# A hybrid attention and convolution step on eight cores: frames loaded once, index scores three per key unit, idle matmuls and early vector work rearranged

## The chip, the cores and the metric

The kernel runs on all eight cores of one Trainium2 chip, on two dies of four cores each. Every core runs the same program on its own part of the input, without any exchange between cores. The time is the device time of the slowest core in microseconds (us). A core has TensorE (PE, with its weight loads shown apart as PEld), VectorE (DVE), ScalarE (ACT), GpSimd (POOL), and SyncE (SP), which here issues all DMA transfers.

## What is computed

One layer of a streaming encoder, for a prompt of 1,024 frames and eight running streams with 16 new frames each. Cut to what matters:

```python
h = rmsnorm(x); q, k, v, iq, ik, iw, glu, ga, gc = split(h @ w_in)
q, k = rmsnorm(q), rmsnorm(k); ik = rmsnorm(ik)          # per head of 64
score = sum_h relu(iq_h . ik / 8) * iw_h                 # index scores, 8 heads
score = where(chunk(key) <= chunk(query), score, -1e30)
sel   = top_k(score, 256)                                # per query
p     = softmax(q . k[sel] / 8 + rel_bias)               # 8 heads, chosen keys alone
A     = (p @ v[sel]) @ w_attn_out
u     = glu_a * sigmoid(glu_b); c = causal_depthwise_conv31(u)
B     = silu(layernorm(c)) @ w_conv_out
x    += (sigmoid(ga) * A + sigmoid(gc) * B) @ w_out
x    += swiglu(rmsnorm(x))                               # hidden width 2816
```

Outputs are the new x, and the new keys, values, index keys and convolution state. All of it is in float32. A core owns 128 prompt frames as queries and one stream; it computes keys and values for up to 1,024 prompt frames itself.

## The kernel before, in words

Frames lie transposed in `x`: 128 partitions (of the 1,024 channels), 8 channel tiles `k`, T = 1040 frames per tile (1,024 prompt frames, 16 stream frames). A core's own frames with 30 frames of history are the last 174 columns, `ext`. They are loaded a second time, into `hown`, ahead of all else.

The program is a list of steps, `STEPS`, written out by `program()`; every engine walks through it in this order and does its part of each step. TensorE's steps in order:

- `warm_up`: 10 matmuls on constants (line 605); `norm_own`: the mean square of the own frames (line 612), from squares by ScalarE (line 990) and sums by VectorE (line 1144).
- 8 `glu` products (174 columns), 4 `iq` products (the index queries), `iw`, 4 query units (`unit` 0 to 3, 144 columns): all by `product` (line 588), each with a weight tile of 512 KB. A weight tile waits for a slot; 6 slots in turn.
- `unit` 4 to 6: index keys (three groups of some 348 frames); `unit` 7 to 18: keys, four pairs of heads by three groups. Each is 24 matmuls (lines 661 to 663): weights and frames are split into a high and a low part. The frames' high part is written by ScalarE (`x_tile(k)`: a square, line 945, and the high part, line 946), the low part by VectorE (`x_low(k)`: the running sum of squares, line 1179, and the low part, line 1181). After each unit comes the mean square of the unit before (`ms`, line 678), an inverse root on ScalarE (lines 979, 980) and the scaling on VectorE (`unit_done`, lines 1225 and 1230), which also gives the PSUM bank back. Units use three banks in turn, so unit 4 waits for `unit_done(1)`.
- `norm` after unit 4: mean squares of all frames (line 621, 627).
- `score` 0 to 7: index scores of one head, 4 matmuls (line 697), two heads behind each of the units 8 to 11; ScalarE's relu (line 1053) and VectorE's weighted sum (line 1356) follow. `score_s`, `heads_s`: the stream's scores.
- `value` 0 to 7 and `value_s` (lines 726 to 728), then the attention: `logits` p (line 753), `turn` p (transposes, line 773), `pv` (line 788), with 16 `gate` products (line 588) between them as filler.
- `conv_sum`, `conv_var` (line 819), `attn_out`, `conv_out`, `out` (line 588), the gated FFN (line 832) and its down product (line 845).

The 256 best keys of a prompt query are found by bits: 32 rounds of counting over the scores (`search`, line 1268, VectorE, 1,024 columns), then `exclude(0)` (lines 1306 to 1313) turns the scores into a mask. The stream's own search runs on ScalarE (`stream_search`, lines 1021 to 1023) in two halves of 16 rounds; between them VectorE makes the lower keys (`low_keys`, lines 1296 to 1299), ahead of its bit 8 (`LOW_AT`). VectorE does two of its 32 rounds after each `ms` step once the scores are complete, the rest while TensorE computes values. Behind `exclude(0)` it makes the stream's values (lines 1413, 1414) out of PSUM, and then the first biased logits (`biased`, line 1374).

VectorE also does half of the depthwise convolution, 62 taps (`convolve`, line 1161), as filler, and splits the index queries (lines 1198, 1133, 1204) behind `norm`.

SP issues transfers in program order on one queue: own frames, then weight tiles in the order of `LOADS`, with a frame tile behind each load whose rank stands in `X_BEHIND`, then the key weights `w_kv`. A DMA that has to wait for a slot holds up all that is behind it.

## Time and profile before

| | us |
|---|---|
| median of three runs | 433.08 (432.43 to 458.6) |
| the profiled execution | 432.5 |
| its span on the slowest core, core 3 | 430.7 (the other seven: 428.1 to 430.1) |
| TensorE busy in it | 409.9 |
| VectorE, ScalarE, GpSimd busy | 237.4, 178.0, 91.2 |
| mean granted clock of core 3, of core 2 | 0.988, 1.000 |

One profiled execution stands behind all rows, on core 3. Times count from the span's first instruction. A line number is that of the kernel before. "Waits" rows say which engine and line stood idle, and whose work ended the idle time last; "issue" is time for which the profile shows no cause. A granted clock of 1.00 is 2.4 GHz and one of 0.50 is 1.2 GHz.

### The profile page before, as it was taken

The page shows a single profiled execution, that of the slowest core. Times are in us where ns is not written, and L with a number is a line of the kernel's source. Part 1 is how long each engine was busy: PE and PEld are TensorE (multiplying, and loading weights), DVE is VectorE, ACT ScalarE, POOL GpSimd, SP SyncE. Part 2 cuts the span into 40 slices and gives each one's busy share as a digit, 9 for nine tenths or more (in the row PEclk, how much of TensorE's full clock was granted, in tenths as well). Part 3 has the DMA queues.
Part 4 walks back from the last instruction along what each step waited for, and adds up shares of the span by engine and source line. Part 5 has one row for each costly group of instructions (what it writes and reads, how often), then busy time and mean ns, then how long its engine had stood idle before and what let it go on. Part 6 is the DMA issues. An engine that isn't in the chain of part 4 may idle for free.

```text
span 430.7 us, 7384 instructions; the slowest of 8 cores (428.1 to 430.7 us)
## 1 busy us (share of the span) xinstructions
PE 409.9 (95%) x2891; PEld 376.6 (87%) x2891; DVE 237.4 (55%) x518; ACT 178.0 (41%) x349; POOL 91.2 (21%) x164
## 2 busy tenths in 40 slices
PE   5899799899999899998999998999999999999997
PEld 4899689798889788876887787999999999999997
DVE  2476969996699898899759552434222222220000
ACT  2555625546339699799752447501200000000000
POOL 1010003203357888843511200000000000000000
PEclk9799999989999999999999999999999999999999
DMA  7999944410300200108999950778878788775782
GB/s 186 308 316 327 338 146 168 126 49 2 97 22 29 98 2 0 49 2 248 326 344 272 165 197 0 242 246 261 275 266 261 270 278 263 274 230 183 269 283 75
DMA packets 28489, 80.69 MB, mean 187 GB/s; under 512 B 4400, under 2 KB 10648, under 8 KB 28200
## 3 DMA queue, kind: packets, MB, share of 16 engines
q1 hardware_dynamic: 28456, 80.23, 59.2%
q8 instruction: 23, 0.38, 0.3%
q14 instruction: 10, 0.08, 0.1%
HBM read 77.31 MB, written 2.91 MB: 186 GB/s over the span
## 4 chain that ended last, share of the span: by engine, by line
PE 68%; DVE 18%; ACT 7%; DMA 4%; issue 2%; SPq 0%; DVEq 0%; ACTq 0%
PE ps L832 20%; PE ps L588 18%; PE ps L845 10%; DMA buf<-in_x 4%; DVE buf L1268 4%; ACT buf L1021 3%; PE ps L661 3%; PE ps L662 3%; PE ps L663 3%; PE ps L753 2%; DVE buf L1133 2%; PE ps L697 2%; PE ps L788 1%; PE ps L678 1%; PE ps L773 1%
## 5 line engine op out<-in xcount | busy, mean ns | idle before, releaser
L588 PEld LDWEIGHTS ps<-buf,buf 128*128 128x128 f32 x768 | 101.1, 192 | 13.3 <-issue 10.3
L588 PE MATMUL ps<-buf,buf 128*128 128x144 f32 (+1 forms) x768 | 103.0, 294 | 7.6 <-DVE buf L1414 1.8
L832 PE MATMUL ps<-buf,buf 128*128 128x144 f32 x704 | 86.6, 286 | 0.0
L832 PEld LDWEIGHTS ps<-buf,buf 128*128 128x128 f32 x704 | 86.4, 190 | 0.0
L1268 DVE TENSOR_SCALAR_CACHE_REDUCE buf<-buf,buf 128x1024 uint8<-128x1024 f32 (+1 forms) x34 | 43.4, 1277 | 0.9
L845 PE MATMUL ps<-buf,buf 128*128 128x144 f32 x352 | 43.3, 286 | 0.0
L845 PEld LDWEIGHTS ps<-buf,buf 128*128 128x128 f32 x352 | 43.2, 190 | 0.0
L661 PE MATMUL ps<-buf,buf 128*128 128x346 f32 (+1 forms) x120 | 40.9, 341 | 0.9 <-DVE buf L1230 0.9
L1021 ACT ACTIVATE buf<-buf,buf 128x1040 uint8<-128x1040 f32 x32 | 37.0, 1156 | 5.7 <-DVE buf L1290 2.7
L662 PE MATMUL ps<-buf,buf 128*128 128x346 f32 (+1 forms) x120 | 38.8, 323 | 0.0
L663 PE MATMUL ps<-buf,buf 128*128 128x346 f32 (+1 forms) x120 | 38.8, 323 | 0.0
L1124 ACT ACTIVATE buf<-buf 128x144 f32<-128x144 f32 x22 | 7.1, 323 | 73.8 <-DVE buf L1475 73.8
L1515 POOL TENSOR_TENSOR buf<-buf,buf 128x174 f32<-128x174 f32 x60 | 33.1, 552 | 5.0
L1514 POOL TENSOR_SCALAR buf<-buf,buf 128x174 f32<-128x174 f32 x60 | 31.3, 522 | 4.4
L726 PE MATMUL ps<-buf,buf 128*128 128x512 f32 x64 | 25.5, 398 | 1.1 <-ACT buf L980 1.1
L1478 DVE TENSOR_TENSOR buf<-ps,buf 128x144 f32<-128x144 f32 x22 | 6.8, 307 | 35.5 <-PE ps L832 35.5
L727 PE MATMUL ps<-buf,buf 128*128 128x512 f32 x64 | 25.4, 397 | 0.0
L661 PEld LDWEIGHTS ps<-buf,buf 128*128 128x128 f32 x120 | 22.9, 191 | 2.5 <-issue 1.7
L728 PE MATMUL ps<-buf,buf 128*128 128x512 f32 x64 | 25.1, 392 | 0.0
L1484 DVE TENSOR_TENSOR buf<-ps,buf 128x144 f32<-128x144 f32 x8 | 2.5, 307 | 40.3 <-PE ps L845 40.3
L662 PEld LDWEIGHTS ps<-buf,buf 128*128 128x128 f32 x120 | 22.9, 191 | 0.9
L1528 POOL TENSOR_TENSOR buf<-buf,buf 128x346 f32<-128x346 f32 (+1 forms) x15 | 14.4, 957 | 43.5 <-ACT buf L964 43.4
(172 smaller groups left out, 551.9 us busy)
## 6 DMA issues: line engine op xcount, KB each, us to landing
buf<-in_w_main SPq DMA_DIRECT2D x92, 512.0 KB, 5.0
buf<-in_w_down SPq DMA_DIRECT2D x16, 512.0 KB, 5.3
buf<-in_w_kv SPq DMA_DIRECT2D x9, 512.0 KB, 11.8
buf<-in_x SPq DMA_DIRECT2D x8, 520.0 KB, 11.0
buf<-in_w_down SPq DMA_DIRECT2D x8, 384.0 KB, 4.1
buf<-in_cache_k SPq DMA_DIRECT2D x1, 2048.0 KB, 18.1
buf<-in_cache_v SPq DMA_DIRECT2D x1, 2048.0 KB, 21.2
bias_scr<-buf SPq DMA_DIRECT2D x1, 1536.0 KB, 6.1
```

The costliest lines, as they stand in the source:

```text
L588: l = mm(dst, w[:, k0 + k], v, start=k == 0, stop=k == len(src) - 1)
L661: mm(dst, hi[:, k], hhi[:, k, r], start=k == 0, stop=False)
L662: mm(dst, hi[:, k], hlo[:, k, r], start=False, stop=False)
L663: l = mm(dst, lo[:, k], hhi[:, k, r], start=False, stop=k == KD - 1)
L726: mm(dst, hhi[:, k, r], kvhi[:, s, k], start=k == 0, stop=False)
L727: mm(dst, hhi[:, k, r], kvlo[:, s, k], start=False, stop=False)
L832: l = mm(dst, tile(step)[:, k], h2[:, k], start=k == 0, stop=k == KD - 1)
L845: l = mm(dst, tile(step, i)[:, k - k0], hid[:, k], start=k == 0, stop=k == FT - 1)
L1021: ch.link(ac(hit_stream, keys, ACT.Sign, bias=half_thr, accum_out=half_sum))
L1268: ch.link(ve.tensor_scalar(hit, sc, t, None, op, ALU.add, accum_out=n))
L1514: ch.link(gp.tensor_scalar(tap, src, w, 0.0, ALU.mult, ALU.add))
L1515: l = gp.tensor_tensor(acc[:, j], tap, acc[:, j], ALU.add)
```

## The change

**Loads.** The own frames are loaded into their place in `x` (5 channel tiles, then 3), and the later frame loads bring only the other 866 columns. The frame tiles move to other ranks between the weight tiles, the last one behind all 16.

**Start.** 17 warm-up matmuls in place of 10, and 4 and 6 more behind the two halves of `norm_own`. ScalarE copies the high index queries (before: VectorE) and the swapped low ones; it does the first key-weight split ahead of the queries' squares. VectorE scales the first query unit ahead of the last frame tile, and the second one behind it. Fewer convolution taps run early.

**Scores.** Three heads per key unit in place of two; heads 0, 3 and 6 are issued in the middle of units 8, 9 and 10. All later steps of the scores and the search come one unit earlier.

**Search and values.** `low_keys` comes ahead of bit 6 in place of 8. ScalarE copies both PSUM parts of the stream's values, which frees the bank; VectorE goes from `exclude(0)` directly to the first biased logits and adds the stream's values after that. `value` 0 to 2 use three banks, as the units do.

**Ends.** `attn_out` 0, `conv_out` 0 and `out` 0 wait for their inputs one by one. A gate product moves from the first logits to behind `conv_var`. ScalarE loads the logarithm's table behind the last exponentials.

```diff
-WARM_UP = 10
-LOW_AT = 8
+WARM_UP = 17
+KEEP_AWAKE = (4, 6)
+LOW_AT = 6
...
-X_BEHIND = (1, 3, 5, 7, 9, 11, 12, 13)
+X_BEHIND = (1, 2, 3, 5, 8, 11, 13, 15)
+EARLY_TAPS = 2
+X_PARTS = ((0, 5), (5, 8))
...
+INSIDE = (0, 3, 6)
...
+        i = u - U_K - 1
+        if 3 * i in INSIDE:
+            s.append(("score", 3 * i))
         s.append(("unit", u))
         if u:
             s.append(("ms", u - 1))
-        i = u - U_K - 1
-        if 0 <= i < H // 2:
-            s += [("score", 2 * i), ("score", 2 * i + 1)]
-        if i == H // 2:
+        s += [("score", h) for h in (3 * i + 1, 3 * i + 2) if 0 <= h < H and i >= 0]
+        if i == 3:
             s.append(("score_s", 0))
-        if i == H // 2 + 1:
+        if i == 4:
             s.append(("heads_s", 0))
...
-            s += [next(gates) for _ in range(3 if i == 0 else 2 if i < 5 else 1)]
+            s += [next(gates) for _ in range(2 if i < 5 else 1)]
...
-            s.append(("conv_var", 0))
+            s += [("conv_var", 0), next(gates)]
...
-        ring = RING - 1 if s[0] in ("unit", "ms") else RING
+        ring = RING - 1 if s[0] in ("unit", "ms") or s in [("value", t) for t in range(3)] else RING
...
-            "value_s": ("v_s_made", 1), "glu_b": ("sig_made", i + 1), "glu_a": ("a_made", i + 1),
+            "value_s": ("v_s_high", 2), "glu_b": ("sig_made", i + 1), "glu_a": ("a_made", i + 1),
...
-                    sp.dma_start(x[:, k], A["x"][:, k]).then_inc(S(f"x_in{k}"), 16)
+                    sp.dma_start(x[:, k, 0:T - EXT], A["x"][:, k, 0:T - EXT]).then_inc(S(f"x_in{k}"), 16)
...
-                l.then_inc(S("own_ms_made"), 1)
+                    if e:
+                        l.then_inc(S("own_ms_made"), 1)
+                    idle_work(KEEP_AWAKE[e])
...
+                    h = 3 * (u - U_K - 1)
+                    if k == KD // 2 and h in INSIDE:
+                        head_score(h)
...
+            split_high(0)
             squares(0)
-            x_tile(7)
             squares(1)
             unit_root(0)
-            split_high(0)
+            x_tile(7)
             squares(2)
             unit_root(1)
+            act.wait_ge(S("iq_made"), 3 * HP)
+            for e in range(2):
+                for to in (e, 1 - e):
+                    ac(iq_high[half(to), :, e], iq[half(e)], ACT.Copy).then_inc(S("iq_split"), 1)
...
-                    stream_search(2 + i % 2)
+                    stream_search(3 if i in (2, 5) else 2)
                 elif kind == "value_s":
                     ac(vn[0:QS, KD], done(step)[0:QS], ACT.Copy).then_inc(S("v_s_high"), 1)
+                    ac(v_s_low[0:QS], done(step)[2 * QS:3 * QS], ACT.Copy).then_inc(S("v_s_high"), 1)
...
-                        stream_search(1)
+                        stream_search(2 if i < 2 else 1)
...
-            x_low(7)
-            split_low(0)
-            for c in range(HP - 1):
-                unit_done(c)
-            convolve(4)
+            split_low(0)
+            unit_done(0)
+            convolve(4)
+            x_low(7)
+            unit_done(1)
+            unit_done(2)
+            convolve(6)
...
-                        convolve(TAPS)
+                        convolve(TAPS if i == U_K else 3 if i < U_K else EARLY_TAPS)
...
                     biased(i)
+                    if i == 0:
+                        stream_values_made()
```

Where the order changes, at three places. First SP's queue, from the thirteenth weight tile (query unit 0) to the first small load; `buf_100` is `x`, `buf_103` the key weights, `buf_125` to `buf_128` weight slots. Before:

```order
L464 DMA buf_125<-in_w_main 128x1024
L494 DMA buf_100<-in_x 128x1040
L464 DMA buf_126<-in_w_main 128x1024
L494 DMA buf_100<-in_x 128x1040
L484 DMA buf_103<-in_w_kv 128x1024
L464 DMA buf_127<-in_w_main 128x1024
L464 DMA buf_128<-in_w_main 128x1024
L502 DMA buf_112<-in_rel_bias 32x8
```

And of the change:

```order
L472 DMA buf_125<-in_w_main 128x1024
L472 DMA buf_126<-in_w_main 128x1024
L502 DMA buf_100<-in_x 128x866
L492 DMA buf_103<-in_w_kv 128x1024
L472 DMA buf_127<-in_w_main 128x1024
L472 DMA buf_128<-in_w_main 128x1024
L502 DMA buf_100<-in_x 128x866
L510 DMA buf_112<-in_rel_bias 32x8
```

The last frame tile has moved behind the first key weights and the last two weight tiles.

Second VectorE around that last frame tile; `buf_108` is the sum of squares, `buf_101` the low part of the frames, `buf_104` the low part of the key weights, `buf_55` and `buf_57` the scaled queries (two rows of each per half of a unit). Before:

```order
L1179 TENSOR_TENSOR buf_108<-buf_108,buf_67 128x1040
L1181 SCALAR_TENSOR_TENSOR buf_101<-buf_100,buf_53,buf_102 128x1040
L1133 TENSOR_TENSOR buf_104<-buf_103,buf_105 128x1024
L1225 SCALAR_TENSOR_TENSOR buf_55<-ps,buf_91,buf_76 64x128
L1225 SCALAR_TENSOR_TENSOR buf_57<-ps,buf_91,buf_76 64x16
```

And of the change, from the split of the key weights to unit 1:

```order
L1156 TENSOR_TENSOR buf_104<-buf_103,buf_105 128x1024
L1246 SCALAR_TENSOR_TENSOR buf_55<-ps,buf_91,buf_76 64x128
L1246 SCALAR_TENSOR_TENSOR buf_57<-ps,buf_91,buf_76 64x16
L1246 SCALAR_TENSOR_TENSOR buf_55<-ps,buf_91,buf_76 64x128
L1246 SCALAR_TENSOR_TENSOR buf_57<-ps,buf_91,buf_76 64x16
L1184 SCALAR_TENSOR_TENSOR buf_98<-buf_97,buf_53,buf_98 128x174 x4
L1207 SCALAR_TENSOR_TENSOR buf_101<-buf_100,buf_53,buf_102 128x1040
L1202 TENSOR_TENSOR buf_108<-buf_108,buf_67 128x1040
L1246 SCALAR_TENSOR_TENSOR buf_55<-ps,buf_91,buf_77 64x128
L1246 SCALAR_TENSOR_TENSOR buf_57<-ps,buf_91,buf_77 64x16
```

Unit 0's scaling and four taps stand ahead of the last frame tile's low part now, its sum of squares behind the low part, and unit 1's scaling behind both.

Third VectorE at the end of the search; `buf_64` holds the scores, `buf_61` the stream's values, `buf_144` the first biased logits. Before:

```order
L1310 SCALAR_TENSOR_TENSOR buf_64<-buf_64,buf_81,buf_123 128x1024
L1313 SCALAR_TENSOR_TENSOR buf_64<-buf_64,buf_121 128x1024
L1413 TENSOR_TENSOR buf_61<-ps,buf_61 16x512
L1414 TENSOR_SCALAR buf_61<-buf_61,buf_89 16x512
L1374 ISA buf_144,buf_94<-ps,buf_64 128x768
```

And of the change:

```order
L1333 SCALAR_TENSOR_TENSOR buf_64<-buf_64,buf_81,buf_123 128x1024
L1336 SCALAR_TENSOR_TENSOR buf_64<-buf_64,buf_121 128x1024
L1397 ISA buf_144,buf_94<-ps,buf_64 128x768
L1397 ISA buf_94 128x1
L1397 ISA buf_144,buf_93<-ps,buf_141,buf_94 128x256
L1397 ISA buf_93 128x1
L1438 TENSOR_TENSOR buf_61<-buf_151,buf_61 16x512
L1439 TENSOR_SCALAR buf_61<-buf_61,buf_89 16x512
```

The stream's values stand behind the first biased logits now and read SBUF (`buf_151`), no longer PSUM.

## Rows read from the trace of the kernel before

**Rows 1.** The page, part 1: busy us, share of the span, instructions.
```profile
PE 409.9 (95%) x2891; PEld 376.6 (87%) x2891; DVE 237.4 (55%) x518; ACT 178.0 (41%) x349; POOL 91.2 (21%) x164
```
**Rows 2.** Waits, whole span: who waited for whom, us in total, times, longest.
```profile
PE ps L612 <- DVE buf L1144: 3.7, 2, 3.1
...
DVE buf L1296 <- ACT buf L1023: 2.2, 1, 2.2
...
PE ps L697 <- DVE buf L1133: 1.9, 1, 1.9
...
PE ps L588 <- DVE buf L1414: 1.8, 1, 1.8
...
PE ps L588 <- DMA buf<-in_w_main: 1.6, 1, 1.6
...
PE ps L726 <- ACT buf L980: 1.1, 1, 1.1
...
PE ps L588 <- issue: 1.0, 1, 1.0
PE ps L588 <- DVE buf L1225: 0.9, 1, 0.9
...
PE ps L819 <- ACT buf L1103: 0.9, 1, 0.9
...
PE ps L588 <- DVE buf L1456: 0.7, 1, 0.7
```
**Rows 3.** Windows: stretch, busy us of PE, PEld, DVE, ACT, POOL; clock, DMA, GB/s.
```profile
10.00:15.00 5.00, 3.38 (x10) 2.96 (x11) 2.73 (x12) 1.78 (x4) 0.00 (x0) 0.50 0.96 270
...
40.00:50.00 10.00, 8.40 (x66) 7.31 (x65) 7.89 (x13) 7.47 (x11) 0.00 (x0) 1.00 1.00 341
...
80.00:90.00 10.00, 8.12 (x37) 6.99 (x36) 9.90 (x23) 4.41 (x6) 0.92 (x1) 0.83 0.02 7
```
**Rows 4.** Chain that ended last, 34 to 55 us: start us, us, what.
```profile
34.22 12.70 DMA buf<-in_x
46.94 1.07 ACT buf L945
48.01 1.05 ACT buf L946
...
52.06 0.40 DVE buf L1225 x2
...
53.15 2.20 PE ps L588 x16
```
**Rows 5.** The page, part 6: issues of frames, KB each, us to landing.
```profile
buf<-in_x SPq DMA_DIRECT2D x8, 520.0 KB, 11.0
...
buf<-in_x SPq DMA_DIRECT2D x2, 348.0 KB, 5.8
```
**Rows 6.** Timeline of VectorE, 48 to 82 us: start us, us, engine, line, operation.
```profile
48.04 1.24 DVE L1179 TENSOR_TENSOR buf<-buf,buf 128x1040 f32<-128x1040 f32 x1 [0.60 <-ACT buf L945]
...
49.20 1.29 DVE L1181 SCALAR_TENSOR_TENSOR buf<-buf,buf,buf 128x1040 fp32r<-128x1040 f32 x1
...
66.46 2.51 DVE L1198 CAST buf<-buf 64x512 fp32r<-64x512 f32 x4
...
71.07 0.88 DVE L1204 CAST buf<-buf 64x512 fp32r<-64x512 f32 x2
...
80.09 1.63 DVE L1161 SCALAR_TENSOR_TENSOR buf<-buf,buf,buf 128x174 f32<-128x174 f32 x5
```
**Rows 7.** Chain that ended last, end of the search: start us, us, what.
```profile
173.12 0.70 DVE buf L1296
...
183.12 1.30 DVE buf L1268 x2
184.82 1.30 DVE buf L1268 x2
...
200.50 0.69 DVE buf L1413
```

More of the change, by code:

```diff
@@ L342, in build @@
         ct_ = place(CT * OWN, o_own).rearrange("p (j t) -> p j t", j=CT)
-        rsc = place(EXT, o_own + CT * OWN)
         o_rs = [room(348) for _ in range(2)]
+        rsc = place(EXT, o_rs[0])
         rs = [place(348, o) for o in o_rs]
@@ L414, in build @@
         o += 2 * NP
+        v_s_low = place(AW, o)
         p_new = place(P, o_iqz + P)
@@ L487, in _ @@
             sp.dma_start(cols, A["cols"]).then_inc(S("cols_in"), 16)
-            for e in range(2):
-                sp.dma_start(hown[:, tiles_of(e)], A["x"][:, tiles_of(e), ext]).then_inc(S(f"xext_in{e}"), 16)
+            for e, (k0, k1) in enumerate(X_PARTS):
+                sp.dma_start(x[:, k0:k1, ext], A["x"][:, k0:k1, ext]).then_inc(S(f"xext_in{e}"), 16)
             for r, n in enumerate(LOADS[:C_GATE]):
@@ L579, in tile, with product @@
                 return wt[slot_of(TILE[step][i])]
-            def product(step, src, n=OWN, k0=0, ready=None):
+            def product(step, src, n=OWN, k0=0, ready=None, each=1):
                 dst = begin(step)[:, 0:n]
@@ L586, in product @@
                     if ready:
-                        pe.wait_ge(S(ready), k + 1)
+                        pe.wait_ge(S(ready), each * (k + 1))
                     l = mm(dst, w[:, k0 + k], v, start=k == 0, stop=k == len(src) - 1)
@@ L603, in warm_up, with idle_work @@
                 pe.wait_ge(S("ones_made"), 3)
-                for _ in range(WARM_UP):
+                idle_work(WARM_UP)
+            def idle_work(n):
+                for _ in range(n):
                     mm(bank(6, P), ones_d, ones_c)
@@ L868, in _ @@
                 elif kind == "score":
-                    head_score(i)
+                    if i not in INSIDE:
+                        head_score(i)
                 elif kind == "score_s":
@@ L900, in _ @@
                 elif kind == "conv_out":
-                    if i == 0:
-                        pe.wait_ge(S("c_made"), 2 * CT)
-                    product(step, [ct_[:, j] for j in range(CT)], k0=CT * (i % 2))
+                    product(step, [ct_[:, j] for j in range(CT)], k0=CT * (i % 2), ready=None if i else "c_made", each=2)
                 elif kind == "attn_out":
@@ L906, in _ @@
                         pe.wait_ge(S("attn_s"), 2)
-                        pe.wait_ge(S("attn_made"), HP)
-                    product(step, [attn[:, c] for c in range(HP)], k0=HP * (i % 2))
+                    product(step, [attn[:, c] for c in range(HP)], k0=HP * (i % 2), ready=None if i else "attn_made")
                 elif kind == "out":
-                    if i == 0:
-                        pe.wait_ge(S("merged"), KD)
-                    product(step, [merged[:, k] for k in range(KD)])
+                    product(step, [merged[:, k] for k in range(KD)], ready=None if i else "merged")
                 elif kind == "ms2":
@@ L986, in _ @@
             roots_and_exps()
-            for e in range(2):
+            for e, (k0, k1) in enumerate(X_PARTS):
                 act.wait_ge(S(f"xext_in{e}"), 16)
-                ac(esq[:, tiles_of(e)], hown[:, tiles_of(e)], ACT.Square).then_inc(S("esq_made"), 1)
+                ac(esq[:, k0:k1], x[:, k0:k1, ext], ACT.Square).then_inc(S("esq_made"), 1)
             act.wait_ge(S("own_ms_made"), 1)
@@ L1048, in _ @@
                         ac(vscale[r, c], vscale[r, c], ACT.Exp, scale=-0.5).then_inc(S("vscale_made"), 1)
+                    act.wait_ge(S("iq_split"), 6)
+                    for e in range(2):
+                        ac(iq_low[half(1 - e), :, e], iq_low[half(e), :, e].bitcast(F32), ACT.Copy).then_inc(S("iq_split"), 1)
                 elif kind == "score":
@@ L1141, in _ @@
             ve.memset(ones_c, 1.0 / CH).then_inc(S("ones_made"), 1)
-            for e in range(2):
+            for e, (k0, k1) in enumerate(X_PARTS):
                 dve.wait_ge(S("esq_made"), e + 1)
-                ve.tensor_reduce(esum[:, e], esq[:, tiles_of(e)].rearrange("p k t -> p t k"), AX.X, ALU.add)\
+                ve.tensor_reduce(esum[:, e], esq[:, k0:k1].rearrange("p k t -> p t k"), AX.X, ALU.add)\
                     .then_inc(S("esq_summed"), 1)
@@ L1182, in x_low @@
                     .then_inc(S("h_split"), 1)
+                if k == KD - 1:
+                    add_squares()
             def index_query(c):
@@ L1193, in split_index_queries @@
             def split_index_queries():
-                dve.wait_ge(S("iq_made"), 3 * HP)
-                for e in range(2):
-                    for to in (e, 1 - e):
-                        ve.tensor_copy(iq_high[half(to), :, e], iq[half(e)]).then_inc(S("iq_split"), 1)
                 dve.wait_ge(S("iq_split"), 4)
@@ L1201, in split_index_queries @@
                     low(iq_low[half(e), :, e], iq[half(e)], iq_high[half(e), :, e]).then_inc(S("iq_split"), 1)
-                dve.wait_ge(S("iq_split"), 6)
-                for e in range(2):
-                    ve.tensor_copy(iq_low[half(1 - e), :, e], iq_low[half(e), :, e].bitcast(F32)).then_inc(S("iq_split"), 1)
             def split_index_keys(g):
@@ L1409, in sum_squares, with stream_values_made @@
                 ve.tensor_tensor(sq2[:, 0], sq2[:, 0], sq2[:, k], ALU.add).then_inc(S("sq2_summed"), 1)
-            v, src = vn[0:QS, KD], done(("value_s", 0))
-            dve.wait_ge(S("v_s_high"), 1)
-            ch.link(ve.tensor_tensor(v, src[2 * QS:3 * QS], v, ALU.add))
-            ve.tensor_scalar(v, v, vscale[0:QS, KD:KD + 1], None, ALU.mult).then_inc(S("v_s_made"), 1)
+            def stream_values_made():
+                v = vn[0:QS, KD]
+                dve.wait_ge(S("v_s_high"), 2)
+                ch.link(ve.tensor_tensor(v, v_s_low[0:QS], v, ALU.add))
+                ve.tensor_scalar(v, v, vscale[0:QS, KD:KD + 1], None, ALU.mult).then_inc(S("v_s_made"), 1)
             for step in STEPS:
```

8 lines of the change are left out of this document (6 added, 2 removed).

## The prediction, made before the change had been run

> **What bounds the kernel now.** I read the page's busy times first: TensorE works 409.9 of 430.7 us [rows 1]. A change that takes no matmul away can win only from the 20.8 us left, or from time at half clock, where TensorE counts as busy. Second the waits [rows 2]: all but the last line is short and single, so each one is a place in the program that can be looked up. Third the windows, for the clock: half rate at 10 to 15 us, and a mean of 0.83 at 80 to 90 us, behind the wait of 1.9 us for VectorE's split of the index keys (L1133); 0.83 over 10 us is 1.7 us lost [rows 2, 3]. Fourth the chain of work that ended last, to learn which of the waits at the start counts: it runs through the last frame tile (landed at 34.22 + 12.70 = 46.92), ScalarE's square and high part (1.07, 1.05), VectorE's scaling of unit 0 (L1225), and TensorE's product of unit 3 (53.15 to 55.35), after which unit 4 starts [rows 4]. So the start is set by transfers. At 40 to 50 us the queues are full, 341 GB/s at a DMA share of 1.00 [rows 3].
>
> **The change part by part.** All sums are against the profiled execution, 432.5 (the median is 0.6 above).
>
> (a) *Start.* Frames were 8 × 520 + 2 × 348 = 4,856 KB [rows 5]; now they are 696 + 8 × 866/1040 × 520 = 4,160 KB, 696 KB less. But the last frame tile now stands behind the first key weights and two weight tiles, 3 × 512 = 1,536 KB. Net 840 KB more ahead of it, 2.5 us at 341 GB/s: it lands at 49.4. Bounds: 51.4, if the 696 KB buy nothing (its packets are as many, only shorter); 48.4, if the queues go somewhat faster in the emptier first 20 us, an estimate from the spread of 270 to 341 GB/s [rows 3]. From landing to unit 4 took 55.35 − 46.92 = 8.4 us. Now: square and high part 2.1 [rows 4], low part 1.3, sum of squares 1.2 [rows 6], scaling of unit 1 about 1.0 (52.06 to 53.15 for unit 0 [rows 4]), hand-overs 0.2: 5.8. ScalarE's inverse root of unit 1 lies beside the low part, since it stands directly behind the high part. Unit 4 starts at 55.2: **−0.1** (−1.1 to +2.0).
>
> What the warm-up and keep-awake matmuls and the earlier own frames give lies ahead of a chain that ends with the last frame tile; the 3.7 us wait of L612 is not on it. The value is nothing, as long as the frames land last. ScalarE's four new index-query copies cost about 0.6 each (VectorE: 2.51 for four [rows 6]), 2.5 us, behind the root of unit 1 and beside VectorE's 3.5 us of low part, sum and scaling; only the squares of unit 3 are queued behind them, whose bank is wanted two units later. The two low copies go the same way behind `norm`.
>
> (b) *A hole ahead of unit 4.* Unit 3's product ended at 55.35. The waits of 1.6 (a weight tile) and 0.9 (L1225, the scaling of unit 0) ahead of it fall away, as the last weight tiles have one frame tile less ahead and unit 0 is scaled earlier: it ends at 52.8, and at 51.1 if the half rate at the start is shorter as well (1.7 less, taken from the other fall of the clock) [rows 2 to 4]. TensorE then idles 2.4 to 4.1 us, longer than the 1.9 after which the clock fell once. I take one such fall, **+1.7** (0 to +3.5, two such stretches). The Trainium skill, page "TensorE: Matmul & The Clock Gate", section "HAM oscillation — how this bites in real kernels", speaks against this part: an array that waits long enough for data goes back to half rate, and the work behind the wait starts cold. The window with 0.83 agrees; by the rule the sum stands as it is, without it 1.7 lower.
>
> (c) *Scores.* VectorE loses six copies (2.51 + 0.88) and one to three taps per unit (1.63 for five, 0.33 each) ahead of the split that head 0 waits for [rows 6]; on the other hand head 0 is asked for half a unit earlier, in the middle of unit 8 in place of behind it. The split is then bound by mean square, root and scaling of the unit before. I take a wait of 0.8 in place of 1.9: **−1.1** (0 to −1.9). With a shorter wait the clock need not fall behind it: **−1.7** (0 to −1.7). The taps come back later in the attention, where VectorE (55% busy [rows 1]) waits for TensorE.
>
> (d) *Values.* `value` 1 waits for a bank behind ScalarE's root (L980), 1.1 us [rows 2]. On three banks of its own it does not: **−1.1** (0 if the root is late for `value` 0 too).
>
> (e) *End of the search.* TensorE's gate product (L588) waits 1.8 us for L1414 [rows 2], the second of two operations that start at 200.50 behind `exclude(0)` [rows 7]. With 0.69 each, they end at about 201.9, so TensorE was ready at 200.0. ScalarE's copy frees that bank now. Next late would be the second logits, which want the first biased logits. The search starts a unit earlier, so two more rounds (1.70 apart [rows 7]) are done by the values: `exclude(0)` ends at 200.5 − 3.4 = 197.1; and the wait of L1296 for ScalarE (2.2 [rows 2]) shrinks as well, to 195.2 at best, if the lower keys asked for two bits earlier (bit 6) still find their half search ready. Plus 1.6 for the first biased logits (a pass of 1.30 over as many columns [rows 7] and two short sums, an estimate): 196.8 to 198.7. TensorE comes to the second logits at 200.0 − 1.1 (d) = 198.9; earlier parts move both. So no new wait, with 0.2 to 2.1 to spare: **−1.8** (0 if ScalarE's first half search is late). The stream's values, 1.4 us, now lie behind, under the gates.
>
> (f) *Ends.* `attn_out` 0 (L588) waits 1.0, the row of "issue" [rows 2], for its last head pair, whose copy stands on ScalarE behind the conv norm's table loads; with one wait per pair, three of four parts run inside it, and one table load is issued earlier: **−0.8** (−0.4 to −1.0). `out` 0 waits 0.7 for L1456 [rows 2]: **−0.7**. `conv_var`'s 0.9 (L819) stays: the moved gate is behind it.
>
> Sum: −0.1 + 1.7 − 1.1 − 1.7 − 1.1 − 1.8 − 0.8 − 0.7 = −5.6, **426.9**. All bounds at their best: −1.1 − 1.9 − 1.7 − 1.1 − 1.8 − 1.0 − 0.7 = −9.3, 423.2; all at their worst: +2.0 + 3.5 − 0.4 − 0.7 = +4.4, 436.9.
>
> **The rivals.**
>
> *A, faster.* The clock holds ahead of unit 4, because the hole is short on the slowest core or earlier idle work keeps it up, and the last frame tile is early: −1.0 in (a), 0 in (b), −1.5 in (c). For it: core 2, which runs the same program, has a mean granted clock of 1.000 over the whole span, so not every wait of this size costs the clock. Against it: the hole is longer than that wait. 426.9 − 0.9 − 1.7 − 0.4 = 423.9, down to 423.
>
> *B, given back.* The pieces of 866 columns move no faster in total than those of 1,040, so the last frame tile lands at 51.4 and unit 4 starts 2 us later; and the second logits take over a part of the gate's wait, 1.0, because the search gains only one round. For it: the queues are saturated, and the packets are as many. 426.9 + 2.1 + 1.0 = 430.0, with one more fall of the clock 431.7. This is also how it looks if "loaded once" does not do what it says.
>
> *C, slower than before.* One mechanism: behind the hole of 2.4 to 4.1 us the array stays at half rate through the index key units and the norm. Each us at half rate costs 0.5; the sum without (b) is −7.3, so it decides from 14.6 us of half rate on; 20 us would give 425.2 + 10 = 435. For it: at the start half rate holds over a whole row, 10 to 15 us, while TensorE is busy all of that row [rows 3]. Against it: behind the 1.9 us wait it lasted 3.4 us.
>
> **How the numbers follow.** The forecast's own case (424.4 to 429.5) has 0.56, A 0.24, B 0.16, C 0.04. The likeliest gives 427.0. To leave out no more than 2 in 10, the range takes the greater part of A and the lower part of B: 422.5 to 431.0; the forecast's own is 424.4 to 429.5. About 2% is what a measurement of this kernel can tell from no change: below 424.4 is faster, above 441.7 slower. A lies below but for a small part, and the lower edge of the forecast's own case adds a little: 0.25. Slower needs C with over 33 us of half rate: 0.02. The rest, 0.73, is within.
>
> **What would show it.** (a) The last frame tile lands at 49 to 50, the chain goes through its low part, its sum and unit 1's scaling, and unit 4 starts near 55; a landing at 48 is A, at 51 B. (b) TensorE idles 2 to 4 us ahead of unit 4, and the windows behind it show a clock under 1. (c) The wait of L697's successor is under 1 us, and the window behind it has a clock of 1.00. (d) The row "PE L726 <- ACT L980" is gone. (e) No wait of a gate for the stream's values, and none of the second logits on the first biased logits. (f) The waits of L588 for L1456 and ahead of `attn_out` are under 0.3. The prediction is wrong if unit 4 starts before 53 or after 58, if the time from unit 4 to the end falls by less than 4 or more than 10 us, or if half rate lasts longer than 5 us behind the hole.

## The result, and the profile after

| | before | changed |
|---|---|---|
| runs of the first comparison that enter the ratio, us | 432.43, 433.08 | 427.78, 428.07 |
| ratio, 95% interval | | 0.9888 (0.9846 to 0.9931) |
| second comparison, median, us | 433.46 (10 runs, 431.89 to 496.69) | 428.47 (5 runs, 427.77 to 429.18) |
| ratio there, 95% interval | | 0.9888 (0.9867 to 0.9910) |
| span of the slowest core in the profile, us | 430.7 | 426.0 |

The median of the four first runs of the changed kernel is 445.42 us, outside the range of the prediction (422.5 to 431.0), because in three of them (444.89 to 445.99), as in two of the four runs before (446.94 and 458.6), in single later ones and in all of the first four experiments (where the kernel before itself took 458.87), whole stretches were granted a lower clock, with either kernel, for which the prediction has no term; such runs are left out of the ratios. What the change itself does is 0.9888 of the time before: 1.1% faster, "the same" by the bound of 2%, and 428.2 on the scale of 433.08, where 427.0 was forecast.

The page of the changed kernel, part 1. TensorE is busy longer than in [rows 1], by the added idle matmuls at the start, in a shorter span:

```profile
PE 413.4 (97%) x2925; PEld 382.0 (90%) x2925; DVE 235.0 (55%) x512; ACT 180.9 (42%) x356; POOL 94.1 (22%) x164
```

TensorE's waits in the changed kernel, core 2, its slowest (who waits, for whom, us in total, times, longest; L678 is a unit's first matmul, L714 an index score, L836 the conv norm, L790 a transpose):

```profile
PE ps L678 <- issue: 2.3, 1, 2.3
...
PE ps L714 <- DVE buf L1156: 1.0, 1, 1.0
PE ps L836 <- ACT buf L1126: 0.9, 1, 0.9
PE ps L790 <- issue: 0.7, 1, 0.7
PE ps L678 <- DVE buf L1251: 0.6, 1, 0.6
...
PE ps L596 <- DVE buf L1475: 0.2, 1, 0.2
```

Against [rows 2] six rows are gone on this core: 1.8 for the stream's values, 1.6 for a weight tile, 0.9 for the scaling of unit 0, 1.1 of `value` 1, 1.0 of `attn_out` and 0.7 of `out`. The first scores wait 1.0 in place of 1.9. Two rows are new: a small one of 0.2 (L596 behind L1475), and the longest behind the first products, as unit 4 waits 2.3 us. The windows of the same core answer to [rows 3] (columns as there):

```profile
40.00:50.00 10.00, 10.00 (x81) 9.14 (x80) 8.34 (x16) 5.18 (x7) 0.00 (x0) 1.00 1.00 293
55.00:65.00 10.00, 8.23 (x37) 7.36 (x37) 6.15 (x21) 4.20 (x10) 0.00 (x0) 0.83 0.35 127
80.00:90.00 10.00, 8.98 (x48) 7.78 (x47) 8.04 (x14) 6.40 (x10) 2.03 (x2) 1.00 0.27 97
```

The clock of 0.83 stands at 55 to 65 us now, behind the new wait; in [rows 3], on core 3, it stood at 80 to 90 us. On core 5, which has the same wait, it did not fall:

```profile
55.00:65.00 10.00, 9.75 (x59) 8.64 (x60) 7.73 (x23) 2.76 (x7) 0.00 (x0) 1.00 0.23 82
```

How the new wait comes about is read on core 5, first in the chain of work (start us, us, what):

```profile
38.27 11.19 DMA buf<-in_x
...
49.48 1.07 ACT buf L958
50.55 1.05 ACT buf L959
51.60 0.17 ACT buf L977
51.77 0.28 ACT buf L992
...
52.08 0.33 ACT buf L993
...
52.45 0.51 PE ps L695 x2
52.97 2.28 issue
55.25 0.40 PE ps L678
```

and then in VectorE's timeline (start us, us, engine, line, operation):

```profile
51.63 1.30 DVE L1207 SCALAR_TENSOR_TENSOR buf<-buf,buf,buf 128x1040 fp32r<-128x1040 f32 x1 [0.23 <-ACT buf L959]
52.85 1.23 DVE L1202 TENSOR_TENSOR buf<-buf,buf 128x1040 f32<-128x1040 f32 x1
54.12 1.03 DVE L1246 SCALAR_TENSOR_TENSOR buf<-ps,buf,buf 64x128 f32<-64x128 f32 x4
```

The last frame tile lands at 49.46. ScalarE makes its square and high part, then the root of unit 1 (L992, L993), which lets TensorE do the mean square of unit 2 (L695). VectorE meanwhile does the tile's low part (L1207), its sum of squares (L1202) and only then the scaling of unit 1 (L1246), which gives unit 4 its bank at 55.2. Root and low part start from the same point, so TensorE idles 2.3 us behind L695 on every core, whatever came before.

Last, VectorE at the end of the search, core 2 (answers to [rows 7]; L1336 writes the mask, L1397 the first biased logits, L1438 and L1439 the stream's values):

```profile
194.60 1.23 DVE L1336 SCALAR_TENSOR_TENSOR buf<-buf,buf 128x1024 f32<-128x1024 f32 x1
195.97 0.96 DVE L1397 CUSTOM_DVE_ANT_0 buf<-ps,buf 128x768 f32<-128x768 f32 x1
...
196.97 0.48 DVE L1397 CUSTOM_DVE_ANT_0 buf<-ps,buf,buf 128x256 f32<-128x256 f32 x1
...
197.38 0.78 DVE L1438 TENSOR_TENSOR buf<-buf,buf 16x512 f32<-16x512 f32 x1
198.19 0.83 DVE L1439 TENSOR_SCALAR buf<-buf,buf 16x512 f32<-16x512 f32 x1
```

The mask is ready at 195.8, the first biased logits at 197.5, and TensorE comes to the second logits at 198.8: no wait, with 1.3 us to spare.

### The profile page after: what moved, and what is told of

It reads as the page before. It is cut to its first block, busy times and chain, and to the rows that moved or that the text cites. A ratio compares the mean times of both kernels' runs of the same rounds, so it can differ in the third digit from the quotient of the medians.

```text
span 426.0 us, 7452 instructions; the slowest of 8 cores (422.9 to 426.0 us)
## 1 busy us (share of the span) xinstructions
PE 413.4 (97%) x2925; PEld 382.0 (90%) x2925; DVE 235.0 (55%) x512; ACT 180.9 (42%) x356; POOL 94.1 (22%) x164
## 2 busy tenths in 40 slices
DMA packets 28489, 79.98 MB, mean 188 GB/s; under 512 B 4400, under 2 KB 10648, under 8 KB 28200
## 4 chain that ended last, share of the span: by engine, by line
PE 83%; DVE 10%; ACT 3%; issue 2%; DMA 2%; SPq 0%; DVEq 0%; ACTq 0%
PE ps L596 20%; PE ps L849 20%; PE ps L862 10%; PE ps L744 4%; PE ps L745 3%; PE ps L743 3%; PE ps L678 3%; PE ps L680 3%; PE ps L679 3%; PE ps L770 3%; PE ps L714 2%; DVE buf L1156 2%; DMA buf<-in_x 2%; PE ps L695 2%; PE ps L790 1%
## 5 line engine op out<-in xcount | busy, mean ns | idle before, releaser
L596 PEld LDWEIGHTS ps<-buf,buf 128*128 128x128 f32 x768 | 99.4, 190 | 4.8 <-issue 4.6
L596 PE MATMUL ps<-buf,buf 128*128 128x144 f32 (+1 forms) x768 | 100.8, 290 | 0.2 <-DVE buf L1475 0.2
L678 PE MATMUL ps<-buf,buf 128*128 128x346 f32 (+1 forms) x120 | 41.6, 346 | 2.9 <-issue 2.3
L862 PEld LDWEIGHTS ps<-buf,buf 128*128 128x128 f32 x352 | 43.2, 190 | 0.0
L680 PE MATMUL ps<-buf,buf 128*128 128x346 f32 (+1 forms) x120 | 39.2, 327 | 0.0
L679 PE MATMUL ps<-buf,buf 128*128 128x346 f32 (+1 forms) x120 | 39.2, 326 | 0.0
L678 PEld LDWEIGHTS ps<-buf,buf 128*128 128x128 f32 x120 | 23.2, 193 | 4.7 <-issue 3.6
L743 PE MATMUL ps<-buf,buf 128*128 128x512 f32 x64 | 25.6, 400 | 0.0
L1555 POOL TENSOR_TENSOR buf<-buf,buf 128x346 f32<-128x346 f32 (+1 forms) x15 | 15.5, 1033 | 39.9 <-ACT buf L977 39.7
## 6 DMA issues: line engine op xcount, KB each, us to landing
buf<-in_cache_k SPq DMA_DIRECT2D x1, 2048.0 KB, 16.1
```

What stands on the lines that cost most here:

```text
L596: l = mm(dst, w[:, k0 + k], v, start=k == 0, stop=k == len(src) - 1)
L678: mm(dst, hi[:, k], hhi[:, k, r], start=k == 0, stop=False)
L679: mm(dst, hi[:, k], hlo[:, k, r], start=False, stop=False)
L680: l = mm(dst, lo[:, k], hhi[:, k, r], start=False, stop=k == KD - 1)
L743: mm(dst, hhi[:, k, r], kvhi[:, s, k], start=k == 0, stop=False)
L862: l = mm(dst, tile(step, i)[:, k - k0], hid[:, k], start=k == 0, stop=k == FT - 1)
```

## The experiments

All edits are to the changed kernel; ratios are to the kernel before, and the changed kernel's own is 0.9888 (0.9867 to 0.9910). Two lengths help where the start differs: from unit 4's first matmul to the end of the span, and to the last `pv`. In the changed kernel the first is 369.2 us on the five cores with one stretch at half rate behind the wait, 370.4 on core 7, where the stretch is twice as long, and 367.7 on the two cores without one (before: 373.0 to 373.9, and 375.4 on core 3).

### The wait ahead of unit 4 filled with idle work

```diff
+                if u == U_IK:
+                    idle_work(15)
                 pe.wait_ge(S("kv_split"), n + 1)
```

> The changed kernel with 15 idle matmuls behind the mean square of query unit 2, where TensorE waits 2.3 us ahead of unit 4. They compute nothing that is used. Theory (the wait makes the clock fall): unit 4 starts where it did, 5.8 to 6.3 us behind the landing of the last frame tile, but the 3.6 us at half rate behind it, seen on six of eight cores, are gone, and the time from unit 4 to the end is 367.7 us on all cores, as on the two cores that kept the clock; 1.8 us less on the slowest core, about 424.2 of span where the changed kernel had 426.0. Rival (half rate has another cause, such as the load of the unit itself): the clock falls as before and the time stays within 0.3 us of the changed kernel.

> The changed kernel with 15 idle matmuls in the 2.3 us wait ahead of unit 4, once more, since FFN stretches at a lower clock covered its time in the first runs. There all cores took 203.6 to 203.8 us from unit 4's start to the last `pv`, where cores of the changed kernel with half rate behind the wait took 205.2. Theory: 1.7 us less than the changed kernel. Rival (the clock finds another place to fall, or the idle work itself is in the way): within 0.5 us of it.

In the first runs the cores 0 to 3 and 5 took 203.6 to 203.8 us from unit 4 to the last `pv`, without half rate in between, where the changed kernel took 205.2 with one stretch. In the second: 427.85 us, 0.9880 (0.9859 to 0.9901), beside 428.47 and 0.9888 for the changed kernel on the same chip. That is 0.6 us and not 1.7, and as the intervals overlap, the time alone shows no gain. Core 0 shows both halves of the reason. First TensorE's timeline, where L617 is the idle work and L680 unit 4, then a window:

```profile
52.51 3.51 PE L617 MATMUL ps<-buf,buf 128*128 128x128 f32 x30
55.78 0.40 PE L680 MATMUL ps<-buf,buf 128*128 128x348 f32 x1
```

```profile
55.00:65.00 10.00, 10.00 (x66) 8.86 (x65) 7.06 (x21) 2.49 (x6) 0.00 (x0) 1.00 0.12 47
```

The clock held, here and on all cores but one (core 4, which fell at 65.0 us, in another place and with TensorE busy in all of the 8 us before): 367.7 us from unit 4 to the end on seven cores, where two of eight had that with the wait. But 15 idle matmuls took 3.3 us, 1 us more than the hole, and unit 4 starts 6.6 us behind the last frame tile in place of 5.8. So the traces bear the theory out: the fall directly behind the wait goes with the wait, at a price of 369.2 − 367.7 = 1.5 us. The filler was too long, and gave half of that back.

### Unit 1 ahead of the last frame tile, first form

```diff
-            x_tile(7)
             squares(2)
             unit_root(1)
+            x_tile(7)
...
-            x_low(7)
             unit_done(1)
+            x_low(7)
             unit_done(2)
             convolve(6)
```

> The changed kernel with the inverse root of query unit 1 ahead of the last frame tile on ScalarE, and its scaling ahead of that tile's low part on VectorE; nothing is left out. Theory (the 2.3 us wait ahead of unit 4 is VectorE's order, as unit 4 needs unit 1's bank at once and the last frame tile only for its last 3 of 24 matmuls): unit 4 starts directly behind the mean square of unit 2, at 52.5 to 54.5, without an idle stretch of more than 0.4 us, the clock stays at full rate, and the slowest core gains 2.3 + 1.8 = 4.1 us: a span near 422, or 0.979 of the kernel before. Rival (the last frame tile is what bounds): the wait moves into unit 4, ahead of its last channel tile, and is about as long; then less than 1 us is gained.

459.44 us, where the kernel before took 458.87 on that chip and `hole_filled` 453.64: neither the theory nor the rival had foreseen that. Unit 4 did start at 52.2 on core 0, 2.9 us earlier than on core 0 of the changed kernel, and ran without a wait inside. The wait came behind it. Core 0, VectorE's timeline and TensorE's waits from 50 to 75 us (L606 is the bias product, L1281 writes the bias rows that it reads):

```profile
56.26 1.03 DVE L1246 SCALAR_TENSOR_TENSOR buf<-ps,buf,buf 64x128 f32<-64x128 f32 x4 [0.97 <-ACT buf L993]
57.32 1.95 DVE L1184 SCALAR_TENSOR_TENSOR buf<-buf,buf,buf 128x174 f32<-128x174 f32 x6
59.18 0.27 DVE L1281 TENSOR_TENSOR buf<-buf,buf 32x128 f32<-32x128 f32 x1
```

```profile
PE ps L606 <- issue: 2.8, 1, 2.8
```

An operation of 0.27 us stood behind unit 2's scaling and six taps, with which the changed kernel fills time that TensorE no longer left. And behind this wait the array stayed at half rate (windows of core 0, clock in the third column from the end):

```profile
60.00:65.00 5.00, 5.00 (x15) 3.27 (x14) 3.71 (x8) 0.00 (x0) 0.00 (x0) 0.50 0.00 0
65.00:70.00 5.00, 5.00 (x21) 4.49 (x22) 0.93 (x3) 0.35 (x2) 0.28 (x2) 0.50 0.00 0
```

From 58.4 to 72.1 on this core, 10 to 14 us on cores 0 to 3: what rival C feared of the change itself happened here, one wait later.

### The start reordered, second form

As above, and the copies of the index queries behind the root of unit 2, and:

```diff
-            unit_done(2)
-            convolve(6)
...
                              far_bias[0:NB].unsqueeze(2).to_broadcast([NB, H, REPS]), ALU.subtract).then_inc(S("relb_made"), 1)
+            unit_done(2)
+            convolve(6)
```

> The changed kernel with the root of query unit 1 ahead of the last frame tile on ScalarE and its scaling ahead of that tile's low part on VectorE, and, since the first form of this edit met a new wait of 2.8 us of the bias product for the bias rows that VectorE makes behind unit 2 and six taps, with those rows directly behind the last frame tile and the index-query copies behind the root of unit 2. Nothing is left out. Theory (both the hole of 2.3 us ahead of unit 4 and the half rate behind it are VectorE's and ScalarE's order): unit 4 starts within 0.4 us behind the mean square of unit 2, at 52.3 to 54.7; no wait over 0.5 us up to `norm`; no half rate between 50 and 80 us; on the slowest core 3 to 4 us less than the changed kernel. Rival (the last frame tile is the bound and a wait turns up in another place up to the index scores): less than 1 us.

425.11 us, 0.9819 (0.9798 to 0.9840), beside 0.9888 for the changed kernel: 0.0069 × 433.35 = 3.0 us less. TensorE between 50 and 65 us on core 0 (windows):

```profile
50.00:55.00 5.00, 5.00 (x37) 4.88 (x36) 4.17 (x10) 4.89 (x11) 0.00 (x0) 1.00 1.00 336
55.00:60.00 5.00, 5.00 (x31) 4.10 (x30) 4.81 (x17) 3.17 (x6) 0.00 (x0) 1.00 0.28 107
60.00:65.00 5.00, 5.00 (x34) 4.76 (x33) 4.94 (x12) 0.82 (x4) 1.69 (x4) 1.00 0.02 6
```

Busy throughout, at full rate. Unit 4 starts at 50.6 to 54.6, by core, where it was 55.1 to 56.8. The last frame tile was not what bound unit 4: three of its 24 matmuls need it, and they need it last. Part of the 4.1 us forecast for the first form was given back at the first scores, whose wait grew from 1.0 to 1.6 us on core 0 (row "PE ps L714 <- DVE buf L1156" of its waits), as the split of the index keys did not come earlier by as much. Half rate between 50 and 80 us, which was not expected, came on two cores at 62.7 to 66.2, with TensorE busy in all of the 8 us before.

### The frame tiles at their former ranks

```diff
-X_BEHIND = (1, 2, 3, 5, 8, 11, 13, 15)
+X_BEHIND = (1, 3, 5, 7, 9, 11, 12, 13)
```

> The changed kernel with the frame tiles at the ranks of the kernel before, in their short form of 866 columns. It separates the bytes from the place in the queue. Theory (696 KB less are worth 2.0 us at 341 GB/s): the last frame tile lands at 44.7 to 45.2 in place of 46.9, and the last two weight tiles 2 us earlier than in the kernel before, at 49.4. Rival (as many packets, so as long): it lands at 46.5 to 47. Unit 4 gains little by either, 0 to 0.7 us, since ScalarE comes to the last frame tile only behind the root of unit 0, at 49 to 51, and the hole ahead of unit 4 stays at 2.3 us.

The last frame tile landed at 43.2 to 45.7 us by core, the median 44.3; before the change it was 45.7 to 47.3, the median 46.6. Smaller tiles at the same ranks are worth 2.3 us there by one execution of each kernel, 2.0 were forecast: loading frames once does shorten the queue, though there are as many packets (28,489 on the pages of both kernels). The time, 454.06 us, beside 453.64 for `hole_filled` and 453.41 for `less_idle_work` on that chip, shows nothing that can be told apart, and the 2.3 us wait ahead of unit 4 is there on cores 0 to 5 (1.4 and 1.5 on the other two).

### Less idle work at the start

```diff
-WARM_UP = 17
-KEEP_AWAKE = (4, 6)
+WARM_UP = 10
+KEEP_AWAKE = (0, 0)
```

> The changed kernel with 10 warm-up matmuls in place of 17 and without the 4 and 6 behind the own frames' mean square. Theory (they are ahead of a chain that ends with the last frame tile): more half rate in the first 20 us, but unit 4 starts at 55.2 on most cores as now; no more than 0.5 us of difference on the slowest core. Rival (TensorE is what is late on the slowest cores, where it runs without a wait from 30 to 54 us): unit 4 starts up to 2 us later there, and the time is 1 to 2 us longer.

> The changed kernel with 10 warm-up matmuls in place of 17, without the 4 and 6 behind the own frames, once more. Theory 1 (the last frame tile's chain hides it): within 0.5 us of the changed kernel. Theory 2 (on the slowest cores TensorE is late after its half rate at the start, so that weight slots come free later, and with them the last frame tile's issue): the last frame tile lands over 1 us later on some cores, unit 4 starts as much later, and the time is 1 to 3 us longer.

The first run gave 453.41 us, the second 428.85, 0.9904 (0.9884 to 0.9923), beside 0.9888 for the changed kernel: 0.4 us, less than the intervals can tell apart. Half rate lasts longer at the start on five of eight cores (6.8 to 10.2 us, where it was 3.4 or none), but the last frame tile lands at 48.5 to 50.5, as in the changed kernel beside it (48.2 to 50.7). So the idle work is all but hidden by the chain of transfers, as forecast. Within this one execution the five cores with half rate at the start have the tile at 49.6 to 50.5 and the three without at 48.5 to 48.9, so that a part of theory 2 is not ruled out.

### The stream's values as before

```diff
-            "value_s": ("v_s_high", 2),
+            "value_s": ("v_s_made", 1),
...
+            ch.link(ve.tensor_tensor(v, src[2 * QS:3 * QS], v, ALU.add))
+            ve.tensor_scalar(v, v, vscale[0:QS, KD:KD + 1], None, ALU.mult).then_inc(S("v_s_made"), 1)
...
                     biased(i)
-                    if i == 0:
-                        stream_values_made()
```

> The changed kernel with the stream's values made as before: VectorE adds them out of PSUM directly behind the search, ahead of the first biased logits, and the bank is free after that. Theory 1 (the search's earlier end removed the wait of 1.8 us, as the mask was ready 3.0 us before the second logits were reached): the values take 1.5 us from 195.9 on, the first biased logits end at about 198.9, where TensorE comes to the second logits at 198.8: a wait of 0 to 0.4 us in all, no change of the time that can be measured. Theory 2 (the copy and the later place removed it): the wait of about 1.8 us is back and the time 1.8 us longer.

428.26 us, 0.9897 (0.9878 to 0.9916): the changed kernel's time. VectorE, core 3:

```profile
195.34 0.68 DVE L1435 TENSOR_TENSOR buf<-ps,buf 16x512 f32<-16x512 f32 x1
196.06 0.49 DVE L1436 TENSOR_SCALAR buf<-buf,buf 16x512 f32<-16x512 f32 x1
196.59 0.96 DVE L1396 CUSTOM_DVE_ANT_0 buf<-ps,buf 128x768 f32<-128x768 f32 x1
```

The values are done at 196.6, some 4 us ahead of the gate product that wants their bank, and the first biased logits end at 198.1, just ahead of the second logits. On core 3 none of TensorE's waits behind unit 4 is longer than in the changed kernel. With the rest of the change in place, the copy and the later place of the stream's values are worth nothing.

### Two score heads behind each unit

```diff
-INSIDE = (0, 3, 6)
+INSIDE = ()
...
+        if 0 <= i < H // 2:
+            s += [("score", 2 * i), ("score", 2 * i + 1)]
```

> The changed kernel with the index scores two heads behind each of the units 8 to 11 as before, none inside a unit, and ScalarE's own half searches as before. Theory 1 (the earlier scores start the search one unit earlier, which is two rounds): the mask is ready 3.4 us later than in the changed kernel, the first biased logits end at about 200.8, and TensorE waits some 2 us at the second logits. Theory 2 (the search ends when its 32 rounds end, whichever unit it starts behind, as VectorE also has more of other work): less than 0.5 us. The wait ahead of the first scores falls from 1.0 us to nearly nothing, as it is asked for half a unit later.

431.57 us, 0.9967 (0.9956 to 0.9979): 3.4 us (0.0079 × 433.35) of the changed kernel's 4.9 are gone. TensorE's waits, core 0 (L771 logits, L597 here a gate product behind ScalarE's copy of an earlier one, which stands behind the first exponentials):

```profile
PE ps L771 <- DVE buf L1398: 2.1, 1, 2.1
...
PE ps L597 <- ACT buf L1103: 1.3, 1, 1.3
```

The mask is ready at 199.15 there, and 2.1 us of wait stand at the second logits, as forecast; a further 1.3 follow on this core. The wait for the first scores is gone. So the three heads per unit, which start the search earlier (with the half searches on ScalarE that go with them), are what keeps the changed kernel free of a wait here.

One more edit bears on this place, and no run takes it back alone: the moved gate product. Before, three gate products stood between the first and the second logits, and the third was the one that waited (TensorE, core 3 of the kernel before; L753 logits):

```profile
195.94 4.08 PE L588 MATMUL ps<-buf,buf 128*128 128x144 f32 x32
201.86 2.20 PE L588 MATMUL ps<-buf,buf 128*128 128x144 f32 x16 [1.83 <-DVE buf L1414]
203.89 1.88 PE L753 MATMUL ps<-buf,buf 128*128 128x512 f32 x4
```

The change leaves two there, so nothing between the two logits wants the bank of the stream's values any more; the next product that does starts at 200.4 on core 2 of the changed kernel, behind the second logits. A third product would also have filled about 2.0 of the 2.1 us here, an estimate from 4.08 for two. With the gate left in its place, the copy might have done without the earlier search; that is not tested.

### One wait for all inputs, four banks

```diff
-s[0] in ("unit", "ms") or s in [("value", t) for t in range(3)]
+s[0] in ("unit", "ms")
...
+                        pe.wait_ge(S("attn_made"), HP)
...
+                        pe.wait_ge(S("c_made"), 2 * CT)
...
+                        pe.wait_ge(S("merged"), KD)
```

> The changed kernel with one wait each for all inputs of `attn_out` 0, `conv_out` 0 and `out` 0, and with `value` 0 to 2 on four banks as before. The three places lie apart and are read apart in the trace. Theory (each wait is its own): `value` 1 waits 1.1 us again, `out` 0 0.7 us; `attn_out` 0 up to 1.0 us, but less if the moved gate product and the earlier table load cover it. The time is 1.8 to 2.8 us longer. Rival (waits ahead of the search only shift work): the 1.1 us at `value` 1 come out of a later wait and only the 0.7 counts.

431.51 us, 0.9964 (0.9946 to 0.9981): 3.3 us (0.0076 × 433.35) slower than the changed kernel. TensorE's waits from 120 to 300 us, core 3 (L743 is a value tile's matmul; L596 behind L1488 is `out` 0, L596 behind "issue" `attn_out` 0):

```profile
PE ps L743 <- ACT buf L998: 1.1, 1, 1.1
...
PE ps L596 <- DVE buf L1488: 0.7, 1, 0.7
...
PE ps L596 <- issue: 0.4, 1, 0.4
```

1.1 + 0.7 + 0.4 = 2.2 are back in the three places. At `attn_out` 0 it is 0.4 and not 1.0, so the moved gate product and the earlier table load cover the other 0.6. The rest, 1.1 us, is not in these places. From unit 4 to the end the cores with one stretch at half rate took 371.6 to 371.7, 2.5 more than the 369.2 of the changed kernel, so that most of the rest lies ahead of unit 4 or in the clock: in the profiled run half rate came twice on the slowest core, 3, at 56.5 to 59.9 and again at 66.7 to 70.1, ahead of all that the edit touches.

### The changed kernel again, and a version beyond it

> The changed kernel itself, beside the others on one chip: 0.989 of the kernel before, as in its first runs; the 2.3 us wait ahead of unit 4 on all cores and half rate behind it on most.

428.47 us, 0.9888 (0.9867 to 0.9910). The wait of 2.3 us stands on all eight cores, half rate behind it on six; on three of these, the slowest core among them, it comes to twice 3.4 us by 69 us.

The version with the reordered start, and head 0 and the gate moved:

```diff
-                    if k == KD // 2 and h in INSIDE:
+                    if k == (KD // 2 if h else KD - 1) and h in INSIDE:
...
-            s += [("conv_var", 0), next(gates)]
+            s += [next(gates), ("conv_var", 0)]
```

> The reordered start, with two more edits: head 0 of the scores ahead of the last channel tile of unit 8 in place of its middle, and the moved gate product ahead of `conv_var` in place of behind it. Theory: the reordered start is worth 3.3 us to the changed kernel, the wait of 1.0 to 1.6 us ahead of head 0 goes, as its index keys are split 1.0 to 1.6 us later than the middle, and the 0.9 us wait of `conv_var` too; `attn_out` 0 may get 0.3 us of wait back. Together 5 us less than the changed kernel, a ratio of 0.977 to the kernel before. Rival (head 0 later only makes heads 1 and 2 wait for ScalarE's relu, and the conv norm is late for its own end): 3.3 us, as the reordered start alone.

422.69 us (421.92 to 423.00), 0.9755 (0.9735 to 0.9775): 5.8 us less than the changed kernel on the same chip. TensorE's waits on core 5, its slowest:

```profile
PE ps L790 <- issue: 0.7, 1, 0.7
PE ps L678 <- DVE buf L1251: 0.6, 1, 0.6
...
PE ps L714 <- DVE buf L1156: 0.2, 1, 0.2
```

The rows of 2.3, 1.0 and 0.9 are gone, and none of the 0.3 us feared at `attn_out` came. From unit 4 to the end it takes 366.2 to 366.9 us.

## Why the prediction was right or wrong

The sum of −5.6 us stood against a measured −4.7 of span, and 427.0 against 427.78 in the profiled run. That they lie so close is in part luck, as two steps failed.

The first is that the sum was made on core 3 alone, while the time is that of the slowest of eight cores; the term that this sized wrongly is the −1.7 in (c), for the half rate behind the first scores. In the trace of before, only core 3 has a clock under 1.00 at 80 to 90 us. Core 1, the second slowest, has the same wait of 1.9 us and kept its clock (window of core 1; columns as in [rows 3]):

```profile
80.00:90.00 10.00, 8.12 (x46) 7.24 (x45) 9.90 (x20) 5.11 (x7) 0.97 (x2) 1.00 0.11 44
```

Its span is 430.1, so with core 3's half rate gone the slowest core could gain 430.7 − 430.1 = 0.6 by this term, not 1.7. In the same way the start of one core stood for all in (a).

The second is the cause in (e): ScalarE's copy, to which the step gave the vanished wait, is worth nothing (428.26 without it).

By its steps:

- **(a) Start, −0.1: the landing and the chain right, the slowest core not.** The last frame tile landed at 49.3 to 49.7 on six cores (49.4 forecast) and unit 4 started 5.8 us later, at 55.1 to 55.5 (55.2 forecast). But on cores 3 and 2 the tile landed at 50.2 and 50.9 and unit 4 started at 56.5 and 56.8: +1.4 on core 2, which sets the time by 0.2 us ahead of core 7. Those two are the cores whose first product started last, at 16.1 and 16.4 us, with half rate up to 17. Whether weight slots and so the transfers came later by this is not shown: in `less_idle_work_2` a core whose first product started at 11.9 had the tile as late as 50.5. The bytes were priced rightly: 2.3 us measured with tiles at their old ranks, 2.0 worked out.
- **(b) The hole ahead of unit 4, +1.7: right on five cores, 1.5 measured.** The hole was 2.3 us (2.4 to 4.1 forecast), and the clock fell on six of eight cores. On core 7 half rate lasted 6.8 us (54.5 to 61.3) and cost 370.4 − 367.7 = 2.7; two of the signs by which the prediction called itself wrong, over 5 us of half rate and less than 4 us won from unit 4 to the end (373.0 to 370.4 there), came true on that core. The chain that ends the hole was the one worked out in (a). What the prediction did not ask is whether unit 4 needs that chain: it is VectorE's order behind the landing that makes it wait. With that order mended 3.0 us are won, nearly twice what the step charged. Of the Trainium skill's page "TensorE: Matmul & The Clock Gate", section "HAM oscillation — how this bites in real kernels", the rule that a long enough wait for data sends the array back to half rate agrees with these windows (0.83 behind the wait, 1.00 with it filled), on six of eight cores; the two others kept the clock with the same wait.
- **(c) Scores, −1.1 and −1.7: the first right, the second true of core 3 alone.** The wait is 1.0 in place of 1.9 (0.8 forecast), and no core has half rate behind it. But seven of eight had none there before, which leaves 0.6 of the 1.7, as above.
- **(d) Values, −1.1: right.** It comes back as 1.1 with four banks.
- **(e) End of the search, −1.8: the size right, the cause partly wrong.** The mask at 195.8 and the first biased logits at 197.5 lie in the intervals worked out, and the second logits come at 198.8 (198.9 forecast). But the step credited ScalarE's copy, which "frees that bank now". Taking the copy and the new order away costs nothing; taking the earlier search away costs 2.1 us at the second logits and up to 1.3 behind them. The step overlooked that behind the moved gate product nothing waits for that bank ahead of the second logits.
- **(f) Ends, −0.8 and −0.7: right to 0.2.** Both waits are gone, 1.0 and 0.7. Of the 1.0 at `attn_out`, the single waits won 0.4; the other 0.6 are put down to the moved gate and the table load by subtraction.

What was missed is small: the wait for a unit's bank behind the high keys fell from 0.9 to 0.6. Of the rivals, A asked for a clock that holds, which two cores had (spans of 422.9 and 423.2, where the slowest has 426.0); the slowest core decides, so it did not come. B's later landing came on two cores, 0.8 and 1.5 us behind the forecast. C did not come with the change, but with `unit1_first`.

## What to carry to other kernels

Where the slowest of eight cores sets the time, read each wait and each fall of the clock on all eight before it enters a sum: a loss that only the slowest core has is worth no more than its distance to the next. Ask of the first operation behind a wait which of its inputs it needs at once: unit 4 needed a free bank at once and the last frame tile only at the end, and the engine that made both did them in the other order, which cost more than any one wait that the change removed. When such a wait is taken away, look for the next thing that was hidden in it, down to operations of 0.27 us. And credit a vanished wait to an edit only when undoing that edit alone brings it back: here undoing the earlier search did, undoing the copy made for it did not, and the moved gate product was not undone alone.

## What was not expected of the hardware

The same wait of 2.3 us was followed by half rate on six cores and not on two, in one execution of one program. Each single stretch lasted 3.4 us and cost 1.5. Half rate also came without a wait: in the kernel before on core 7 at 63.7 us, in `start_reordered` on two cores at 62.7, and in `hole_filled_2` on core 4 at 65.0, each with TensorE busy in all of the 4 us before. What brings it there stays open. Behind the wait of 2.8 us in `unit1_first` it was 10 to 14 us on cores 0 to 3; core 0 also has 0.81 at 35.4 to 43.1 us in that execution, so whether the wait alone explains the length stays open.
